# Both token blocks of the first group gathered row by row, and the expert table read as one u pass and one v pass over 512 tokens

### What does this kernel compute?

```python
def _peer(h, w_q, keys, u_tab, v_tab):
    ...
    def chunk(xc):                                   # TOKEN_CHUNK = 128 tokens
        q = (xc @ w_q).reshape(TOKEN_CHUNK, PEER_HEADS, 2, PEER_HALF)
        s = jnp.einsum('thpd,hpnd->thpn', q, keys).astype(jnp.float32)
        top_s, top_i = lax.top_k(s, PEER_TOPK)
        cand = top_s[:, :, 0, :, None] + top_s[:, :, 1, None, :]
        best_s, best_j = lax.top_k(cand.reshape(TOKEN_CHUNK, PEER_HEADS, PEER_TOPK * PEER_TOPK), PEER_TOPK)
        ...
        expert = i1 * PEER_KEYS + i2
        g = jax.nn.softmax(best_s, axis=-1)
        u = jnp.take(u_tab, expert, axis=0)
        act = jax.nn.gelu(jnp.einsum('thkd,td->thk', u, xc).astype(jnp.float32), approximate=False) * g
        vv = jnp.take(v_tab, expert, axis=0)
        return jnp.einsum('thk,thkd->td', act.astype(vv.dtype), vv)
```

### What does the change do?

- Of the first group (256 tokens), both blocks are now gathered: 256 slots (`SLOTS`), of which 120 lie in the u pass and 136 in the v pass. `slots_of(k)` gives the slots of a tile. The second group (512 tokens, four blocks) is dense.
- The table is read once, `u` in a first pass of 128 tiles and `v` in a second. The u pass takes all 512 columns, and Gelu's results go to DRAM (`act_scratch`); the v pass loads them back, multiplies them by the gates and adds into all eight PSUM banks.
- 128 gate steps, all within the u pass: one in each of tiles 20 to 115, four in each of tiles 116 to 123 (`steps_of`). None lie ahead of it. Searches (`search_of`) are half of one in each of tiles 0 to 17, and a quarter in each of tiles 20 to 111.
- All remainders of table tiles are made by GpSimd; before, VectorE made those of `u` and of half the `v` tiles.
- `h` stays in SBUF (`n_hi`, `n_lo`) in place of a trip through DRAM.

The diff, cut to its core:

```diff
...
-STAGE = 64
-PHASES = ((0, 1), (2, 3, 4))
-GATHERED = 5
-WIDTH = tuple(P * len(b) for b in PHASES)
-Q_FIRST = (0, 4)
-GROUP = (0, 0, 1, 1, 1, 1)
-FIRST_STEPS = WIDTH[0] // 4
-STEPS = 5 * P // 4
-EARLY = 8
-LAG = 2
+STAGE = 32
+QUARTERS = SEQS[1] // STAGE
+STEPS = SEQS[1] // 4
+SLOTS = 2 * P
+SEARCH_BODIES = 5
+CROWDED = 29
+AHEAD = 2
...
+        def slots_of(k):
+            if k < 4 * SEARCH_BODIES:
+                return ()
+            if k < 4 * CROWDED:
+                return (k - 4 * SEARCH_BODIES,)
+            j = 96 + 2 * (k - 4 * CROWDED)
+            return (j, j + 1) if k < P + 8 else (k,)
+        def steps_of(k):
+            if k < 4 * SEARCH_BODIES or k >= P - 4:
+                return ()
+            if k < 4 * CROWDED:
+                return (k - 4 * SEARCH_BODIES,)
+            return tuple(range(96 + 4 * (k - 4 * CROWDED), 100 + 4 * (k - 4 * CROWDED)))
+        def search_of(k):
+            if k < 4 * SEARCH_BODIES - 2:
+                return k // 2, (0, 1) if k % 2 == 0 else (2, 3)
+            if k < 4 * SEARCH_BODIES or k // 4 + 4 > 31:
+                return 0, ()
+            return k // 4 + 4, (k % 4,)
...
+            def store_act(k):
+                sp.wait_ge(gelu_done, k + 1)
+                sp.dma_start(act_dram[k], act_out[:, k % 4, :]).then_inc(act_stored[k % 4], 16)
+            def load_gates(i, half):
+                after(sp, coef_ready, 4 * i - 4)
+                src = gate_dram[:, :, bass.ds(4 * i, 4), :]
+                sp.dma_start(gate_in[:, half].rearrange("p q j s -> p q (j s)"),
+                             src.rearrange("q p j s -> p q (j s)")).then_inc(gate_loaded[half], 16)
...
+            for k in range(P):
+                i, t = k // 4, k % 4
+                load_tile(k + 4)
+                if t == 0 and 0 < i < SEARCH_BODIES:
+                    load_scores(sp, False, 2 * i + 1)
+                if t == 2 and i < SEARCH_BODIES - 1:
+                    load_scores(sp, False, 2 * i + 2)
+                if t == 0 and SEARCH_BODIES <= i < 27:
+                    load_scores(sp, False, i + 5)
+                if k == P - 1:
+                    for half in range(2):
+                        sp.wait_ge(gates_stored[half], 16 * QUARTERS // 2)
+                    load_gates(0, 0)
+                    load_act(0, 0)
+                if k:
+                    store_act(k - 1)
...
+            def step(i, t, half, last=False):
                 if not last:
...
+                    K = 4 * i + (P + 4 + t)
+                    sp.wait_ge(lo_ready, K - 3)
+                    sp.dma_start(raw[:, t, :], table[bass.ds(4 * i + (t + 4), 1), :, D:2 * D].rearrange("a p n -> (a p) n")
+                                 ).then_inc(raw_in[t], 16)
+                    load_act(i + 1, t)
...
+            def score(k, t):
+                pe.wait_ge(lo_ready, k + 1)
                 after(pe, gelu_done, k - 1)
-                h = (h_a, h_b)[n]
                 pairs = []
                 for c in range(KC):
-                    uh, ul = u_hi[:, t % 2, c, :], u_lo[:, t % 2, c, :]
-                    pairs += [(uh, h[:, 0, c, :]), (uh, h[:, 1, c, :]), (ul, h[:, 0, c, :])]
-                products(ps[:, t % 2, 0:WIDTH[n]], pairs, True, True).then_inc(s_done, 1)
-            def combine(n, k, t, start=False, stop=False):
-                pe.wait_ge(v_lo_ready, k + 1)
+                    uh, ul = t_hi[:, t % 2, c * P:(c + 1) * P], t_lo[:, t % 2, c * P:(c + 1) * P]
+                    pairs += [(uh, n_hi[:, c, :]), (uh, n_lo[:, c, :]), (ul, n_hi[:, c, :])]
+                products(ps[:, t % 2, :], pairs, True, True).then_inc(tile_done, 1)
+            def combine(k, t, start=False, stop=False):
+                pe.wait_ge(lo_ready, k + (P + 1))
                 pe.wait_ge(c_lo_ready, k + 1)
                 j = t % 2
-                for tb in range(WIDTH[n] // P):
+                for tb in range(4):
+                    if start and tb == 2:
+                        pe.wait_ge(gelu_done, P)
+                        pe.wait_ge(g_copied, STEPS)
                     ch, cl = c_hi[:, j, tb * P:(tb + 1) * P], c_lo[:, j, tb * P:(tb + 1) * P]
                     for f in range(2):
-                        vh_, vl = v_hi[:, j, f * 512:(f + 1) * 512], v_lo[:, j, f * 512:(f + 1) * 512]
-                        last = products(ps[:, 4 - 2 * n + 2 * tb + f, :], [(ch, vh_), (ch, vl), (cl, vh_)], start, stop)
-                    if stop and n:
+                        vh_, vl = t_hi[:, j, f * 512:(f + 1) * 512], t_lo[:, j, f * 512:(f + 1) * 512]
+                        last = products(ps[:, bank_of(tb) + f, :], [(ch, vh_), (ch, vl), (cl, vh_)], start, stop)
+                    if stop:
                         last.then_inc(last_done, 1)
-                if not (stop and n):
-                    last.then_inc(v_done, 1)
-            def gate_step(s, t, taken):
+                if not stop:
+                    last.then_inc(tile_done, 1)
...
+            def split_tile(i, t):
+                after(act, raw_in[t % 4], 16 * i + 16 * (t // 4 + 1))
+                after(act, tile_done, 4 * i + (t - 1))
+                copy(t_hi[:, t % 2, :], raw[:, t % 4, :]).then_inc(hi_ready, 1)
...
+            def lower_tile(K, t):
+                pool.wait_ge(hi_ready, K + 1)
+                G.tensor_tensor(t_lo[:, t % 2, :], raw[:, t % 4, :], t_hi[:, t % 2, :].bitcast(F32), ALU.subtract
+                                ).then_inc(lo_ready, 1)
...
+            def use_slot(j):
+                row_dot(j, j % 4, j // P)
+                if j:
+                    dve.drain()
+                    row_add(j - 1, (j - 1) % 4, (j - 1) // P, opens=(j - 1) % P == 0)
+            for k in range(P):
+                i, t = k // 4, k % 4
+                block = (i + 1 - SEARCH_BODIES) // 8 + 2 if (i + 1 - SEARCH_BODIES) % 8 == 0 else None
+                if block is not None and t == 0:
+                    shift_block(block % 2, 1)
+                for s in steps_of(k):
+                    hot_keys(s)
+                for j in slots_of(k):
+                    if j == 0:
+                        dve.wait_ge(x_in, 32)
+                    use_slot(j)
+                m, parts = search_of(k)
+                for part in parts:
+                    search(False, m, P * (m // 8 % 2) + 16 * (m % 8), part)
+                if block is not None and t == 2:
+                    half = block % 2
+                    norm_block(half, 1, block, sel[:, 2, half * P:(half + 1) * P], sel_ready)
...
+            def turn(i, t, half, static=None, last=False):
+                if static is not None:
+                    slots = slots_of(static)
+                    use_slot(slots[0])
+                else:
+                    dve.wait_ge(row_in[t], 16 * i + 16 * (P // 4 + 1))
+                    V.tensor_tensor_reduce(out=rows[:, t, 0:D], in0=rows[:, t, 0:D], in1=x_tok[:, 1, :], scale=1.0,
+                                           scalar=0.0, op0=ALU.mult, op1=ALU.add, accum_out=dot[:, t:t + 1]
+                                           ).then_inc(dotted, 1)
+                if not (last and t == 3):
+                    split_coef(4 * i + (t + 1), t + 1)
+                if static is not None:
+                    for j in slots[1:]:
+                        use_slot(j)
+                if not (last and t >= 2):
+                    over = t >= 2
+                    if over:
+                        dve.wait_ge(act_loaded[t - 2], 16 * i + 32)
+                        dve.wait_ge(gate_loaded[1 - half], (8 * (i - half) + 16) if half == 0 else 8 * (i - 1) + 32)
+                    else:
+                        dve.wait_ge(act_loaded[t + 2], 16 * i + 16)
+                        dve.wait_ge(gate_loaded[half], 8 * (i - half) + 16)
+                    c = act_in[:, (t + 2) % 4, :].rearrange("p (q s) -> p q s", q=QUARTERS)
+                    tt(c, c, gate_in[:, 1 - half if over else half, :, (t + 2) % 4, :], ALU.mult).then_inc(coef_ready, 1)
+                if static is None:
+                    dve.drain()
+                    row_add(4 * i + (P + t - 1), (t + 3) % 4, 1)
...
+            for k in range(2 * P):
+                if k + 1 < 2 * P:
+                    lower_tile(k + 1, k + 1)
+                for j in slots_of(k):
+                    if j + AHEAD < SLOTS:
+                        gather(j + AHEAD)
...
+            split_tile(0, 0)
+            for k in range(P):
+                stage, t = (k // 4 - SEARCH_BODIES) // 8 + 1, k % 4
+                if t == 0 and (k // 4 - SEARCH_BODIES) % 8 == 0 and stage:
+                    take_block(stage)
+                split_tile(k // 4, t + 1)
+                if k:
+                    gelu(k - 1)
+                for s in steps_of(k):
+                    scale_hot(s)
+                    if s:
+                        copy_gates(s - 1)
+                if k == P - 4:
+                    copy_gates(STEPS - 1)
+                for j in slots_of(k):
```

(171 more changed lines are left out.)

652 lines of the change are left out of this document (172 added, 480 removed).

### What does the profiler show before the change?

One profiled execution on the slowest core, in us unless ns is written; L12 is line 12 of the kernel. 1 busy time (PEld: TensorE's weight loads), 2 busy tenths in 40 slices (PEclk: granted clock), 3 DMA queues, 4 the chain that ended last, 5 costly groups with the idle time before them and its releaser, 6 DMA issues.

```text
span 3077.8 us, 48017 instructions
## 1 busy us (share of the span) xinstructions
PE 2858.5 (93%) x15047; PEld 2437.2 (79%) x15047; DVE 2261.4 (73%) x4114; ACT 1405.4 (46%) x2697; POOL 686.4 (22%) x408
## 2 busy tenths in 40 slices
PE   5979889998997879999999999999999999999997
PEld 4758756655665768989888888889999999999996
DVE  5869226755877588889999999786777777767776
ACT  2231234442123594456666666644444444444443
POOL 1013035221232004433333333411111111111110
PEclk9999999999998999999999999999999999999999
DMA  7547522121233338656566566698777777777773
GB/s 282 208 178 297 213 84 79 59 79 57 95 135 122 139 146 299 220 183 223 194 228 235 176 235 237 211 387 311 283 276 272 276 277 277 275 272 284 276 269 119
DMA packets 227751, 651.74 MB, mean 212 GB/s; under 512 B 15328, under 2 KB 132448, under 8 KB 202464
## 3 DMA queue, kind: packets, MB, share of 16 engines
q1 hardware_dynamic: 188960, 447.47, 41.6%
q0 software_dynamic: 19200, 136.32, 12.0%
q10 hardware_dynamic: 19520, 67.11, 5.6%
HBM read 591.60 MB, written 59.24 MB: 211 GB/s over the span
## 4 chain that ended last, share of the span: by engine, by line
PE 58%; DVE 22%; DVEq 6%; issue 6%; ACT 4%; DMA 3%; POOL 1%; ACTq 0%; PEldq 0%; SPq 0%; PEld 0%
PE ps L858 39%; PE ps L549 6%; PE ps L534 4%; DVE arena L1517 3%; DVE u_lo L1823 2%; PE ps L561 2%; DMA arena<-in_weights 1%; DVE cand L1497 1%; DVE bestf L1478 1%; DVE hot L1802 1%; DMA ring<-in_weights 1%; ACT hot2g L1273 1%; DVE c_lo L1850 1%; DVEq L1496 1%; DVE hot L1805 1%
## 5 line engine op out<-in xcount | busy, mean ns | idle before, releaser
L858 PE MATMUL ps<-h_b,u_hi 128*128 128x384 f32 x2048 | 523.1, 336 | 2.6 <-DVE u_lo L1823 2.6
L858 PE MATMUL ps<-v_hi,c_hi 128*128 128x512 f32 x1280 | 503.0, 393 | 5.6 <-POOL v_lo L2108 3.8
L858 PE MATMUL ps<-v_lo,c_hi 128*128 128x512 f32 x1280 | 502.8, 393 | 0.0
L858 PE MATMUL ps<-v_hi,c_lo 128*128 128x512 f32 x1280 | 501.5, 392 | 0.0
L2108 POOL TENSOR_TENSOR v_lo<-raw_v,v_hi 128x1024 fp32r<-128x1024 f32 x128 | 319.3, 2495 | 647.6 <-ACT v_hi L1250 647.6
L858 PE MATMUL ps<-h_a,u_hi 128*128 128x256 f32 x2048 | 383.3, 288 | 6.0 <-DVE u_lo L1823 6.0
L858 PEld LDWEIGHTS ps<-h_b,u_hi 128*128 128x128 f32 x2048 | 373.9, 188 | 12.8 <-DVE u_lo L1823 3.0
L1261 ACT CAST c_hi<-coef 128x256 fp32r<-128x256 f32 (+1 forms) x256 | 117.9, 460 | 582.3 <-PE ps L858 315.8
L858 PE MATMUL ps<-h_b,u_lo 128*128 128x384 f32 x1024 | 344.5, 336 | 0.0
L2043 POOL TENSOR_TENSOR w_lo<-ring,w_hi 128x1024 fp32r<-128x1024 f32 x76 | 188.8, 2490 | 666.4 <-ACT w_hi L998 560.9
L2113 POOL DMA_INDIRECT staged<-in_rows,sel_t x128 | 129.9, 1015 | 909.9 <-DVE hot2g L1889 884.4
(11 more groups left out here) (208 smaller groups left out, 5180.7 us busy)
## 6 DMA issues: line engine op xcount, KB each, us to landing
raw_u<-in_table SPq DMA_DIRECT2D x256, 512.0 KB, 5.2
raw_v<-in_table SPq DMA_DIRECT2D x256, 512.0 KB, 4.0
ring<-in_weights SPq DMA_DIRECT2D x44, 2048.0 KB, 8.1
gate_scratch<-staged ACTq DMA_DIRECT2D x8, 4096.0 KB, 13.4
arena<-in_weights ACTq DMA_DIRECT2D x24, 1024.0 KB, 9.5
gate_in<-gate_scratch SPq DMA_DIRECT2D x64, 384.0 KB, 5.5
gate_in<-gate_scratch SPq DMA_DIRECT2D x64, 256.0 KB, 4.3
gate_scratch<-staged ACTq DMA_DIRECT2D x2, 3840.0 KB, 16.9
```

Source lines behind the costliest of these rows:

```text
L858: last = mm(out, a, b_, start=start and x == 0, stop=stop and x == len(pairs) - 1, skip_group_check=True)
```

### How long did it take before?

| what | value |
|---|---|
| time, median of 3 | 3079.87 us |
| span of the profiled execution | 3077.8 us |
| PE busy | 2858.5 us (93%) |
| DVE busy | 2261.4 us (73%) |
| ACT busy | 1405.4 us (46%) |
| POOL busy | 686.4 us (22%) |
| HBM | 591.60 MB read, 59.24 MB written |
| DVE, remainder of a u tile (`u_lo`, 1024 elements) | 1219 ns, 256 times |
| DVE, 1500 to 1600 us: `coef` times gates, 256 elements | 714 ns |
| DVE, 1500 to 1600 us: `c_lo`, 256 elements | 416 ns |
| DVE, whole span: `coef` times gates, 384 elements (phase 1) | 553 ns |
| POOL, issue of one gather | 1015 ns |

### What was expected?

The prediction took VectorE to bound the u pass and the DMA, narrowly, the v pass: 1048 + 12 (filling) + 955 (u) + 762 (v) + 23 (end) = 2800 us, range 2725 to 2895.

### What happened to the run time?

Faster: a run takes 5.1% less time than it did.

The kernel takes 2921.9 us (median of 4, 2919.08 to 2924.72) against 3080.2 us before: ratio 0.9488, 95% interval 0.9474 to 0.9501, 5.1% less.

A forecast was written before the change was run, and what follows sets the result against it.

The forecast's parts named there:

- TensorE's share: Both new passes: scaled by columns, a tile takes 5.5 us of TensorE, so TensorE stops being the limit.
- The u tile with a slot, a gate step and a quarter search: u pass: VectorE sets these 92 tiles at 7.4 us each, 681 us.
- 6.2 us of VectorE busy time: u pass tile: 3.7 us left of the old 6.1, plus dot 1.22 and addition 1.29.
- 1.2 for drains and hold-ups together: u pass tile: drains and VectorE operations held up while GpSimd works lift 6.2 us busy to 7.4.
- The v tile: v pass: the DMA is narrowly the limit, 5.8 us for 2.1 MB, 5.95 with stalls, 762 us in all.
- 360 GB/s at most: v pass: the DMA's ceiling, from 276 GB/s at a share of 0.76, giving 5.8 us per tile.
- VectorE has about 5 us: v pass: VectorE's work per tile, below the DMA's 5.8 us.
- The turn between the passes: Between u and v pass: the forecast sum has no term for it.
- The ten u tiles that stand in no other group: u pass: the other ten tiles take about 6 us each, 60 us.
- The eight crowded tiles: u pass: about 12.5 us each, 100 us.
- the first 18 tiles: u pass: the 18 search tiles take 6.3 us each, 113 us.
- The way to a slower kernel: Both passes: gathers issued two slots ahead and GpSimd's holds set 8 us per tile, 3130 us; slower 0.03.

### Why was the prediction right in its direction and wrong in its size?

**The main cause of the outcome.** The kernel went from 3080.2 to 2921.9 us because the change took TensorE's load off the path: four dense blocks in place of five, and no gate steps ahead of the first score. With the fifth block's matmuls put back alone the kernel took 3012.3 us in place of 2921.9. The first score starts at 1050.2 in place of 1148.5 us, by the two traces; no run isolates this part. The gain stops where VectorE and GpSimd take over. With all work of the 256 gathered slots left out, TensorE is busy all the time in a stretch of either pass and the kernel takes 2614.9 us. The slots thus cost 307 us now; before, 128 of them ran beside a TensorE that was at 100% in its phase with VectorE at 71%.

**TensorE's share: right.** Scaling the old tile by its columns gave 5.5 us for a tile of either new pass; with GpSimd's subtraction cut in the v pass, and with the slots left out, a v tile took 5.44. That VectorE would set the u tile was right too: with six more matmuls in each, the u tiles with gate steps did not get longer.

**The u tile with a slot, a gate step and a quarter search was forecast at 7.4 us: this is the step that failed.** It took 8.13, which over 92 tiles is 67 of the 122 us missed. Forecast were 6.2 us of VectorE busy time and 1.2 for drains and hold-ups together; this 1.2 is the term that was too small. Measured were 1.21 us of holds and 1.08 idle. The holds are shown by a run: with GpSimd's subtraction cut to 32 columns in the u pass the tile took 6.92 us, of which VectorE was busy 5.84. About 0.7 us of holds was already within the forecast's 6.2, by our estimate: its part for searches and gate steps was read from a stretch of the old kernel in which a product of 512 elements had 2186 ns and a cast 1379, each once in four tiles, against 692 and 182 unheld. How much is held depends on where the subtraction falls. And 0.61 of the 1.08 us was a wait that the forecast did not name: in ScalarE's program the coefficient of the gathered row stood behind the scaling of the one-hots and a copy. With only that order changed the kernel took 2848.1 us.

The Trainium skill, GPSIMD Engine Reference, Specifications, says that GpSimd shares its SBUF interfaces with VectorE and contends with VectorE instructions that have two SBUF inputs or run in a two-port mode. The trace agrees for an operation with two inputs: the sum of 256 elements took 2618 ns, and 477 with the subtraction cut. A copy of 16 elements (1982 ns) and a cast of 32 (741), with one input each, were stretched as well; no trace shows in which mode they ran. The searches' maxima (291 to 295 ns) were not stretched.

**The v tile was forecast at 5.95 us by the DMA: nearly the right number by luck, for the wrong reason.** It took 5.99. The step that failed is "360 GB/s at most": with the subtraction cut, the DMA moved 385 GB/s and the tile took 5.44 us; with an eighth of the bytes left out (0.26 of 2.1 MB) it stayed at 5.98. "VectorE has about 5 us" failed too, as it counted the engines as side by side. In one tile read in order of time, VectorE's chain is a scaled addition (1.28 us), GpSimd's subtraction, which ends 2.25 us after it, what is left of the dot (1.1) and two shorter operations (0.6 each), 5.8 us, with 0.2 us of start. That the subtraction and the slots' work set the tile together is shown: with either left out it took 5.44. That they do so in series on VectorE alone is not shown, because the start of the subtraction hangs on a ring of waits that is just as long: TensorE's tile and the wait for its end (5.77 us), ScalarE's rounding (1.13), the subtraction (3.35), what is left of the dot (1.1) and `c_lo` (0.66), 12.0 us for two tiles. No run separates the two.

The Trainium skill, DMA: Bandwidth & Descriptors, Specifications and Bandwidth, puts the limit of HBM per core at about 358 GB/s when its neighbour streams too and the ceiling of the fabric at 435. The 385 measured here, on one core alone, lie between.

**The turn between the passes was not in the sum.** It stands in the waits of the trace for 2050 to 2105 us (who waited for whom: us in total, times, longest):

```profile
...
POOL rows L1969 <- DVE g_acc L1761: 22.3, 6, 7.3
...
PE ps L857 <- DVE c_lo L1727: 21.3, 1, 21.3
DVE rows L1752 <- DMA rows<-in_rows,pick_e: 13.3, 5, 5.5
...
DVE act_in L1723 <- DMA act_in<-act_scratch: 8.3, 1, 8.3
...
```

A tile with two slots needs two gathers, which are issued only two slots ahead, and VectorE waited up to 5.5 us for those late in the u pass; then the first stored results had to come back. The ten u tiles that stand in no other group, and the turn, took 88 us in place of 60. The first 16 v tiles took 128 us in place of 95: the first eight of them carry two slots each, where the forecast counted one tile like another. They took 76 us, and 50 with the slots left out. The granted clock was 0.83 to 0.91 in 2120 to 2200 us, and what that cost was not isolated. With the slots left out TensorE stood still for 11 us between the passes in place of 21. The eight crowded tiles (four gate steps and two slots each) cost 8 us more than forecast. Against all this stand 17 us from the first 18 tiles, where half a search per tile hid under TensorE's 5.4 us.

The way to a slower kernel was forecast as a rhythm of 8 us in both passes, from gathers issued only two slots ahead together with GpSimd's holds. The 8 us came true in the u pass only, and not by the gathers: in 1300 to 1700 us VectorE's dot waited for none.

### What carries over to other kernels?

When a bottleneck's load is cut, sum up the next engine's tile instruction by instruction, and add VectorE's two-input operations and GpSimd's elementwise work as if they shared one queue: in the v tile here 3.9 us of the one and 2.4 of the other, 6.3 together, did not fit in the 5.4 that TensorE needs, and the tile took 5.99. It is an upper estimate, as they overlap in part, and short copies and casts can be held as well. Read the programs of the helping engines for order: a small result that stands behind longer work there is a wait in every tile, and moving it took 74 us off this kernel with no work left out. A duration much longer than the same form has elsewhere in the trace can be a wait, even where the engine counts as busy.

### What did the runs show of the hardware that was not expected?

- The hold seems to go both ways: in the v pass GpSimd's subtraction, which starts beside a scaled addition there, took 3336 ns in the mean against 2402 with the fifth block's matmuls put back, where it no longer does. The issue of a gather took 1758 ns, against 993 with the subtraction cut; what stretched it was not tested.
- A copy of 16 elements on VectorE took 1982 ns in the mean in the u pass, and 217 once GpSimd's subtraction was short.
- More matmuls made the u tile shorter: with the fifth block's put back it took 7.74 us in place of 8.13. The same subtraction then held other VectorE operations, 0.8 us per tile in place of 1.2; VectorE's idle time was 1.08 us in both.
- The DMA moved 385 GB/s in a stretch of 100 us, with GpSimd's subtraction cut in the v pass, more than the 360 that a share of 0.76 at 276 GB/s had promised.
